# Layer 0 experts on 192 dense tokens and 64 gathered ones, stored key one-hots, modulation rows on four column groups

**Profiler page.** How to read it: one execution, slowest core, us unless ns; L and a number is a source line. 1 busy time by engine, 2 the same in 40 slices (tenths; PEclk the granted TensorE clock), 3 DMA queues, 4 the chain that set the end, 5 groups by cost and what they waited for, 6 DMA issues and landing times.

```text
span 2135.4 us, 31126 instructions; the slowest of 8 cores (2119.4 to 2135.4 us)
## 1 busy us (share of the span) xinstructions
PE 1904.1 (89%) x12208; PEld 1417.2 (66%) x12208; DVE 1440.5 (67%) x3211; ACT 670.8 (31%) x1286; POOL 777.2 (36%) x347
## 2 busy tenths in 40 slices
PE   4999889999989899999999999999997987775986
PEld 1824478888674488888888888888895854422332
DVE  3852745554358899999999999999744954164433
ACT  2412522223152144344334444333444411110000
POOL 0500031222061045555555555555443501104552
PEclk8986789999799789999999999999998998786998
DMA  9541200000455424444444444444456330336994
GB/s 297 178 172 52 79 1 1 1 1 11 158 195 200 159 80 158 159 158 158 155 151 151 153 150 153 157 159 158 163 193 200 119 119 0 150 126 212 333 321 161
DMA packets 35795, 304.34 MB, mean 143 GB/s; under 512 B 5869, under 2 KB 6638, under 8 KB 20546
## 3 DMA queue, kind: packets, MB, share of 16 engines
q1 hardware_dynamic: 20018, 244.67, 32.2%
q0 software_dynamic: 15632, 57.66, 8.4%
HBM read 301.75 MB, written 0.57 MB: 142 GB/s over the span
## 4 chain that ended last, share of the span: by engine, by line
PE 51%; DVE 17%; POOL 11%; ACT 9%; DMA 7%; issue 4%; SPq 0%; DVEq 0%; ACTq 0%; POOLq 0%
PE psum L973 16%; POOL vs L519 10%; PE psum L804 7%; PE psum L583 5%; DMA ring<-in_u_rows,shared 5%; DVE shared L1757 5%; PE psum L630 3%; ACT vs L2240 3%; DMA ring<-in_stream 2%; PE psum L638 2%; ACT us L2221 2%; PE psum L1100 2%; PE psum L1171 1%; PE psum L1228 1%; ACT shared L2243 1%
## 5 line engine op out<-in xcount | busy, mean ns | idle before, releaser
L519 POOL TENSOR_TENSOR vs<-ring,vs 128x1024 fp32r<-128x1024 f32 x128 | 476.3, 3721 | 486.2 <-ACT vs L2240 486.2
L973 PE MATMUL psum<-vs,gs 128*128 128x512 f32 x1536 | 403.7, 400 | 19.2 <-POOL vs L519 19.2
L973 PE MATMUL psum<-xs,us 128*128 128x256 f32 x3072 | 415.9, 286 | 0.6 <-ACT wd L2228 0.6
L973 PEld LDWEIGHTS psum<-xs,us 128*128 128x128 f32 x3072 | 394.5, 192 | 11.1 <-issue 0.6
L973 PEld LDWEIGHTS psum<-vs,gs 128*128 128x128 f32 x1536 | 272.9, 189 | 73.7 <-POOL vs L519 27.6
L1757 DVE TENSOR_TENSOR shared<-shared,wd 128x256 f32<-128x256 f32 x128 | 224.7, 1756 | 75.8 <-ACT shared L2243 75.8
L583 PE MATMUL psum<-ring,condT 128*1 128x512 f32 x352 | 170.4, 644 | 21.4 <-DMA ring<-in_stream 21.1
L1717 DVE TENSOR_TENSOR ohA<-rep,shared 128x1024 bf16<-128x1024 bf16 x256 | 174.2, 681 | 0.0
L1735 DVE TENSOR_TENSOR us<-ring,us 128x1024 fp32r<-128x1024 f32 x128 | 155.7, 1216 | 7.5 <-ACT us L2221 7.4
L1926 DVE SCALAR_TENSOR_TENSOR arena<-ring,psum 128x1024 f32<-128x1024 f32 x52 | 63.5, 1221 | 110.5 <-DMA ring<-in_u_rows,shared 96.7
L2240 ACT ACTIVATE vs<-ring 128x1024 fp32r<-128x1024 f32 x128 | 134.3, 1049 | 3.9 <-PE psum L973 3.8
(11 more groups left out here) (453 smaller groups left out, 2753.8 us busy)
## 6 DMA issues: line engine op xcount, KB each, us to landing
ring<-in_stream SPq DMA_DIRECT2D x114, 2048.0 KB, 9.5
ring<-in_dft SPq DMA_DIRECT2D x1, 2048.0 KB, 8.2
arena<-in_filter POOLq DMA_DIRECT2D x1, 1216.0 KB, 15.8
x<-in_x SPq DMA_DIRECT2D x1, 1024.0 KB, 20.3
shared<-in_masks SPq DMA_DIRECT2D x1, 1024.0 KB
arena<-in_window POOLq DMA_DIRECT2D x1, 1024.0 KB, 24.4
ring<-in_u_rows,shared POOLq DMA_INDIRECT x52
ring<-in_v_rows,shared POOLq DMA_INDIRECT x52
```

The lines of the kernel that those rows point to most:

```text
L519: nc.gpsimd.tensor_tensor(vs[:, n % 2, 1, :], table(JOB[("uv", 0)], n)[1], vs[:, n % 2, 0, :].bitcast(F32), ALU.subtract).then_inc(s("v_lo ...
L973: ins = mm(out, a[ka], b[kb], start=start and n == 0, stop=stop and n == 2, skip_group_check=True)
```

**Starting point.**

| | us |
|---|---|
| median of three runs | 2142.28 |
| profiled execution, its own time | 2137.18 |
| span of its slowest core (8 cores: 2119.4 to 2135.4) | 2135.4 |
| TensorE matmul busy | 1904.1 (89%) |
| VectorE busy | 1440.5 (67%) |
| GpSimd busy | 777.2 (36%) |
| ScalarE busy | 670.8 (31%) |

**Reference program.**

```python
def peer_ffn(h, w_q, sub_keys, u_tab, v_tab):
    def blk(xb):
        q = (xb @ w_q).reshape(TOKEN_BLOCK, PEER_HEADS, 2, PEER_DKEY // 2)
        s = jnp.einsum('thpd,hpnd->thpn', q, sub_keys).astype(jnp.float32)
        s1, i1 = lax.top_k(s[:, :, 0], PEER_TOPK)
        s2, i2 = lax.top_k(s[:, :, 1], PEER_TOPK)
        ...
        top_s, pos = lax.top_k(cand, PEER_TOPK)
        idx = jnp.take_along_axis(cidx, pos, axis=-1)          # 16 of 16384 rows, per token and head
        g = jax.nn.softmax(top_s, axis=-1).astype(xb.dtype)
        act = jax.nn.gelu(jnp.einsum('thkd,td->thk', u_tab[idx], xb))
        return jnp.einsum('thk,thkd->td', g * act, v_tab[idx])
...
ms = jnp.split(silu(c) @ w_mod[li] + b_mod[li], 6)             # 12 rows of 512 columns per layer, 1024 deep
xs = xs + ms[5] * peer_ffn(modulate(rmsnorm(xs, norm_g[li, 1]), ms[3], ms[4]), *pp)
```

**Modification.** The first 192 tokens stay dense; the last 64 take 64 sets of 128 picked rows of U and of V by indirect DMA, with the dot products on VectorE, gelu, gate and scaling on ScalarE, and the sum on GpSimd. The gathers use the third ring slot; the dense stream uses the other two as four half slots of 1 MB. One matmul now covers both halves of the activations (384 columns), VectorE sums the two, and the two low halves of `gs` share stationary tiles with the 64 dense tokens of the second tile. `wd` is stored with the tokens innermost, and the key one-hots `ohA` of the 24 groups are made once and kept. A modulation row has its eight products on four column groups of 32 with a stationary operand of 32 equal columns, and a product with a vector of quarters brings it into columns; all four first jobs are done so, and the four `mod0c` jobs run after `mod0b` instead of just before the scans.

```diff
+DENSE = 192
+SPARSE = T - DENSE
+SIDE = DENSE - P
+assert SPARSE == SIDE == P // 2
+PICKS = SIDES // 2 * TOPK
+ROWSETS = SPARSE * PICKS // P
+NG = DENSE // BUILD
+HALF = SLOT // 2
...
+        s_gate, s_dot, s_gelu, s_weight = (shared[:, 2752 + ROWSETS * n:2752 + ROWSETS * (n + 1)] for n in range(4))
+        s_row = shared[:, 3008:3008 + ROWSETS].bitcast(U32)
+        s_out = shared[:, 3328:3328 + D]
...
-        wd = sb("wd", [P, 2, T, SLICE])
+        wd = sb("wd", [P, 2, SLICE, DENSE])
+        ohA_a = sb("ohA_a", [P, 4, QUADS, P, QUAD], BF16)
...
+        s_u, s_v = ([ring[:, RING - 1, D * (2 * m + n):D * (2 * m + n + 1)] for n in range(2)] for m in range(2))
...
+                if j == UV_END:
+                    for n in range(P):
+                        if n < 4:
+                            sp.wait_ge(s("slot_used"), TURN[UV_BEFORE[n // 2]] + 1)
+                        else:
+                            sp.wait_ge(s("u_lo"), n - 3)
+                            sp.wait_ge(s("v_lo"), n - 3)
+                        sp.dma_start(half_slot(n), io["uv"][n]).then_inc(s("uv_landed%d" % (n % 4)), 16)
...
+            def gather_u(q):
+                if q >= 2:
+                    pool.wait_ge(s("s_dotted"), q - 1)
+                pool.indirect_dma_start(s_u[q % 2], None, io["u_rows0"],
+                                        bass.IndirectOffsetOnAxis(ap=s_row[:, q:q + 1], axis=0)
+                                        ).then_inc(s("s_u_landed%d" % (q % 2)), 16)
...
             for n in range(P):
                 pool.wait_ge(s("v_hi"), n + 1)
-                nc.gpsimd.tensor_tensor(vs[:, n % 2, 1, :], table(JOB[("uv", 0)], n)[1],
-                                        vs[:, n % 2, 0, :].bitcast(F32), ALU.subtract).then_inc(s("v_lo"), 1)
+                nc.gpsimd.tensor_tensor(vs[:, n % 2, 1, :], table(n)[1], vs[:, n % 2, 0, :].bitcast(F32),
+                                        ALU.subtract).then_inc(s("v_lo"), 1)
+                q = n // 2
+                if n % 2 == 0 and q + 2 < ROWSETS:
+                    gather_u(q + 2)
+                if n % 2 == 1:
+                    pool.wait_ge(s("s_scaled"), q + 1)
+                    at_least(pool, "s_added", q)
+                    nc.gpsimd.tensor_tensor(s_out, s_out, s_v[q % 2], ALU.add).then_inc(s("s_added"), 1)
+                    if q + 2 < ROWSETS:
+                        gather_v(q + 2)
...
-                for k in range(KD):
-                    ins = mm(b[0:1, :], condT[:, k:k + 1], w[:, k, :], start=k == 0, stop=k == KD - 1)
-                    if k == 0 and job in ASIDE and n > 0:
-                        ins.then_inc(s("aside_used"), 1)
-                    if k == 0 and job not in ASIDE and stage != "mod0":
-                        hand_back(ins)
+                for half in range(2):
+                    for j in range(4):
+                        k = 4 * half + j
+                        ins = mm(b[32 * j:32 * j + 32, :], condB[:, k, :], w[:, k, :], start=half == 0, stop=half == 1)
+                        if k == 0 and job not in ASIDE and job > 0 and job != UV_END:
+                            hand_back(ins)
                 full(ins, g)
...
-                    ins = nc.tensor.transpose(b[:, m:m + 1], mod_rows[n % 2][:, m * P:(m + 1) * P], ident[0:1, 0:1])
-                    if m == 0 and n == count - 1 and MOD_JOB[stage] in ASIDE:
-                        ins.then_inc(s("aside_used"), 1)
-                    if m == 0 and stage == "mod0":
+                    ins = mm(b[:, m:m + 1], mod_rows[n % 2][:, m * P:(m + 1) * P], quarters[:], start=True, stop=True)
...
             adaln_jobs("mod0b")
+            adaln_jobs("mod0c")
...
+            b = bank_free(pe, "spread0", 0)
+            full(mm(b[:, 0:3 * PICKS].rearrange("p (n c) -> p n c", n=3), twice[P - SPARSE:P, :],
+                    picking[0].pick[P - SPARSE:P, :, :], start=True, stop=True), 0)
+            for h in range(2):
+                b = bank_free(pe, "spread0", 4 + 2 * h)
+                for k in range(4):
+                    for e in range(2):
+                        ins = mm(b[SPARSE * e:SPARSE * (e + 1), k * P:(k + 1) * P], hT[:, 4 * h + k, DENSE:T], ident[:],
+                                 start=True, stop=True)
+                full(ins, 4 + 2 * h)
...
-            def products(out, a, b, start, stop, used=False):
-
-                for n, (ka, kb) in enumerate(((0, 0), (0, 1), (1, 0))):
-                    ins = mm(out, a[ka], b[kb], start=start and n == 0, stop=stop and n == 2, skip_group_check=True)
-                    if used and n == 0:
-                        hand_back(ins)
-                return ins
-
-            def v_tile(n, t, start=False, stop=False, used=False):
+            def u_product(n, groups):
+
+                h = psum[:, HBANK[n % 2], 0:2 * DENSE].rearrange("p (c t) -> p c t", c=2)
+                for k in range(KD):
+                    u_hi, u_lo = (us[:, n % 2, a, k * P:(k + 1) * P] for a in range(2))
+                    mm(h, u_hi, xs[:, :, k, 0:DENSE], start=k == 0, stop=False, skip_group_check=True)
+                    ins = mm(h[:, 0], u_lo, xs[:, 0, k, 0:DENSE], start=False, stop=k == KD - 1, skip_group_check=True)
+                    if k == KD // 2 - 1 and groups:
+                        group(groups[0])
+                ins.then_inc(s("h_ready"), 1)
+
+            def v_whole_tile(n):
+                g_hi, g_lo = gs[:, n % 2, 0:P], gs[:, n % 2, DENSE + SIDE:2 * DENSE]
                 for h in range(2):
-                    ins = products(psum[:, 2 * t + h, :], [gs[:, n % 2, a, t * P:(t + 1) * P] for a in range(2)],
-                                   [vs[:, n % 2, b, 512 * h:512 * h + 512] for b in range(2)],
-                                   start, stop, used and h == 0)
-                    if stop:
-                        full(ins, 2 * t + h)
+                    v_hi, v_lo = (vs[:, n % 2, a, 512 * h:512 * h + 512] for a in range(2))
+                    out = psum[:, h, :]
+                    mm(out, g_hi, v_hi, start=n == 0, stop=False, skip_group_check=True)
+                    mm(out, g_hi, v_lo, start=False, stop=False, skip_group_check=True)
+                    ins = mm(out, g_lo, v_hi, start=False, stop=n == P - 1, skip_group_check=True)
+                    if n == P - 1:
+                        full(ins, h)
+
+            def v_side_tile(n):
+                for h in range(2):
+                    v_hi, v_lo = (vs[:, n % 2, a, 512 * h:512 * h + 512] for a in range(2))
+                    mm(psum[:, 2 + h, :], gs[:, n % 2, P:DENSE + SIDE], v_hi, start=n == 0, stop=n == P - 1,
+                       skip_group_check=True)
+                    ins = mm(psum[0:SIDE, 2 + h, :], gs[:, n % 2, P:DENSE], v_lo, start=False, stop=n == P - 1,
+                             skip_group_check=True)
...
-                build = n < P - SLICE
-                g = NG + PER_STEP * n
+                groups = step_groups(n)
                 pe.wait_ge(s("u_lo"), n + 1)
-                at_least(pe, "gelu_done", n - 1)
-                for k in range(KD):
-                    ins = products(psum[:, HBANK[n % 2], 0:T], [us[:, n % 2, a, k * P:(k + 1) * P] for a in range(2)],
-                                   [xs[:, b, k, :] for b in range(2)], k == 0, k == KD - 1)
-                    if k == KD // 2 - 1 and build:
-                        group(g)
-                ins.then_inc(s("h_ready"), 1)
+                at_least(pe, "h_summed", n - 1)
+                u_product(n, groups)
                 if n > 0:
                     v_waits(n - 1)
-                for t in range(TILES):
-                    used = t == 1 and n % 2 == 1 and n < P - 1
-                    if used:
-                        pe.wait_ge(s("v_lo"), n + 1)
-                    if n > 0:
-                        ins = v_tile(n - 1, t, start=n == 1, used=used)
-                        if t == TILES - 1:
-                            ins.then_inc(s("v_done"), 1)
-                    if build and t == 0:
-                        group(g + 1)
+                    v_whole_tile(n - 1)
+                if len(groups) > 1:
+                    group(groups[1])
+                if n > 0:
+                    v_side_tile(n - 1).then_inc(s("v_done"), 1)
             v_waits(P - 1)
-            for t in range(TILES):
-                v_tile(P - 1, t, stop=True)
+            v_whole_tile(P - 1)
+            v_side_tile(P - 1)
+            pe.wait_ge(s("h_summed"), P)
+            pe.wait_ge(s("joined_ready"), 1)
+            pe.wait_ge(s("side_copied"), 1)
+            pe.wait_ge(s("s_added"), ROWSETS)
+            for h in range(2):
+                b = bank_free(pe, "join0", 4 + h)
+                mm(b, joined[:, SIDE:SIDE + P], side_out[:, 512 * h:512 * h + 512], start=True, stop=False)
+                full(mm(b, joined[:, 0:P], s_out[:, 512 * h:512 * h + 512], start=False, stop=True), 4 + h)
...
-            for n in range(2):
-
```

(184 more changed lines are left out.)

138 lines of the change are left out of this document (92 added, 46 removed), and 2 rows, old and new, of the table STAGES.

**Forecast.** TensorE was taken to bound the dense expert stage. In us, 2142 - 167 (products) - 12 (first gate build) + 25 (waits) - 45 (modulation rows) + 12 (spreading and joining) = 1955, range 1885 to 2045.

**Outcome.** Slower: a run takes 6.5% more time than it did.

The kernel after took 2281.47 us (median of four runs, 2279.32 to 2286.55) against 2142.46 us (median of four, 2137.41 to 2246.83): a ratio of 1.0655, with a 95% interval of 1.0631 to 1.0679.

A forecast was written before the change was run, and what follows sets the result against it.

The forecast's parts named there:

- The products: Dense stage: wider U products, fewer gate groups; a step of 5.45 us, 4.6 at the end, about 167 us saved.
- GpSimd's load: Dense loop: GpSimd needs 4.8 us a step at 2.41 us an operation and hides; at 3.90 us, 7.05 us.
- The term for waits: Dense stage: waits coming from GpSimd take 25 us off the gain.
- The slow rival: Dense loop bound by GpSimd at 7.05 us or more, late gathers, modulation rows load-bound: about 2190 us; slower 0.06.
- The modulation rows: All stages: a row drops from over 7 to about 2 us on TensorE; limited by loads, only 45 us gained.
- spreading and joining the gathered tokens: Work added for the gathered tokens, costing about 12 us.
- The first gate build: First build of gates in the dense stage: 24 groups instead of 32, about 12 us saved.

**Why the prediction missed.**

**What happened.** The kernel became 6.5% slower, 2281 against 2142 us, where 1955 us with a range of 1885 to 2045 us was forecast. The main cause is the addition of gathered V rows on GpSimd. GpSimd operations that read SBUF and VectorE operations with two SBUF operands ran one after the other in every trace of this case, and with 64 additions of 2.5 us in the dense loop VectorE waited for about 5.8 of the 15.6 us of a pair of steps, 2.2 us behind the addition and the rest behind the subtractions around it. With that addition cut to 8 of 1024 columns the kernel took 2060 us, less than the kernel before; with fills of nearly the same length in its place it took 2125 us; and an addition of the same size put into the kernel before, which has no gathers, made it 5.5% slower (2257 us in its profiled run, against 2139 us). So about 140 to 150 of the 221 us that the addition costs are owed to its reading SBUF beside VectorE, and the rest comes with the time that it takes in GpSimd's queue.

A slower TensorE is not the cause. Its granted clock changed from pair to pair of steps in the kernel after, and from 861 to 1595 us the pairs at 1.00 took 15.58 to 15.60 us, pairs at 0.78 took 15.60 to 15.65 us.

The Trainium skill, page "SBUF — State Buffer", section "SBUF: two separate sides", says that the two engines share a pair of ports under an exclusive lock held for a whole instruction: a VectorE operation takes it in a two-port mode, or, against a GpSimd operation that reads SBUF, with two SBUF inputs. The traces agree: with the additions, ends of waiting operations lie 0.09 to 0.21 us behind GpSimd's end, reads of PSUM pass at 0.55 us, and beside a fill a one-hot takes 0.21 us.

**The products: right where gates are built.** The prediction put a building step at 5.45 us of TensorE by the wider products and fewer gate groups. With the work on the 64 gathered tokens left out (124 of 128 gathers gone, dots, scalings and additions on 8 columns) it measured 5.41 us, TensorE busy 99.5%, and the whole kernel 1996 us. The dense stage then was 158.6 us shorter than before, against 167 forecast. At the end of the stage, without building, a step took 5.4 us where 4.6 was forecast. Waits for GpSimd are in the chain there too (an 8-column dot takes 1.90 us, until GpSimd's end), but what sets the step was not tried.

**GpSimd's load: the step that failed.** The term for waits was put at 25 us. It measured 289 us: from the first to the last subtraction the kernel after took 976.3 us, and 687.4 us with the work on the gathered tokens left out. The prediction read the 3.90 us subtractions of the kernel before as a clash with one strided product on VectorE, which would go once it was contiguous, and so counted GpSimd as 4.8 us a step that hides behind TensorE. The short durations came, 2.41 us, but the time did not vanish: it moved to VectorE's operations, 0.22 us ones that took 2.43. The kernel before shows what lay behind its subtraction from 1504.43 to 1508.33 us:

```profile
1504.53 0.41 DVE L1721 TENSOR_TENSOR ohB<-ohE,shared 128x192 bf16<-128x192 bf16 x2
1504.87 1.21 DVE L1735 TENSOR_TENSOR us<-ring,us 128x1024 fp32r<-128x1024 f32 x1
```

The 3.90 us before were 2.41 us of work and 1.5 us of waiting for VectorE's 1.21 us subtraction and a one-hot product, and the slow gate product of 2.01 us waited in turn until 0.46 us after GpSimd's end. The two engines' times had to be added, not compared with TensorE one by one. Per pair of steps of the kernel after that sum is 2 x 2.41 + 2.50 on GpSimd, 2 x 1.22 + 1.21 for the U halves and the dot, and about 3.6 us of short two-operand work on VectorE (three one-hots and their products, two gate products, two pairs of low halves), 14.6 us, where 15.6 were measured and TensorE needs 10.8. The sum is an estimate: the same count gives 12.4 us for the kernel with the addition on 8 columns, where 11.9 were measured.

**The slow rival: right in its engine, wrong in its form.** The way to a slower kernel that the prediction named had GpSimd stay at 3.90 us an operation and bound the loop at 7.05 us a step or more, with late gathers, about 2190 us. The loop took 7.81 us with GpSimd at 2.4 to 2.5 us and gathers that landed in time: with 124 of 128 gathers left out the time fell by only 24 us, to 2257 us. Its chance, 0.06, was far too small for something that only a guess about the strided product spoke against.

**The modulation rows: 45 us forecast, none came.** The row itself was foreseen: from over 7 us to about 2 us on TensorE. It fell from 7.03 to 1.92 us where the granted clock was 1.00, and all rows together from 170.4 us for 22 to 65.8 us for 24. But not the kernel. The fences show rows of the kernel before, the last two just ahead of the scans, and then of the kernel after, the first two behind the attention's projections, in the timeline. The rows of 8.56 us ran at a granted clock of 0.81, that of 3.64 us at 0.50.

```profile
113.41 7.03 PE L583 MATMUL psum<-ring,condT 128*1 128x512 f32 x16
...
256.53 8.56 PE L583 MATMUL psum<-ring,condT 128*1 128x512 f32 x16 [1.12 <-DMA ring<-in_stream]
...
266.20 8.56 PE L583 MATMUL psum<-ring,condT 128*1 128x512 f32 x16 [0.75 <-DMA ring<-in_stream]
...
275.85 2.23 POOL L493 MEMSET ring<- 128x2560 f32 x1 [8.40 <-PE psum L597]
```

```profile
151.62 3.44 PE L676 MATMUL psum<-ring,condB 128*32 128x512 f32 x16 [1.65 <-DMA ring<-in_stream]
159.35 3.64 PE L676 MATMUL psum<-ring,condB 128*32 128x512 f32 x16 [4.29 <-DMA ring<-in_stream]
...
275.81 2.23 POOL L555 MEMSET arena<- 128x2560 f32 x1 [97.68 <-DVE arena L1584]
...
588.17 1.92 PE L676 MATMUL psum<-ring,condB 128*32 128x512 f32 x16
```

Ahead of the scans the rows now wait for their loads (4.29 us ahead of one) and come every 6 to 8 us, as the prediction had said of a job of 2 MB. And the clearing of scan memory, which the scans need, started at 275.85 us behind the last row before and at 275.81 us behind VectorE's L1584 now. The four rows that were moved had filled time in which VectorE was at work; placed earlier they delayed it (the VectorE operation at this point released GpSimd at 265.2 us before, at 275.8 us now) as much as their absence saved, and the first scan product starts at 280.9 us, as before at 281.0. That both effects cancel is read from the traces; no run took the move alone. The stretch behind the dense stage became 8.3 us longer; 12 us were put down for spreading and joining the gathered tokens.

**The first gate build: 12 us forecast, less than none came.** Gate products span 725.4 to 760.7 us before and 727.8 to about 766 us after, although 24 groups are built instead of 32. Two of the 24 kept one-hots lie scattered in the spare columns of the token buffer, and their writes take 4.7 us where the others take 0.68; TensorE stood idle over 4 us ahead of the products of each. The timeline of the kernel after:

```profile
754.40 0.69 DVE L1831 TENSOR_TENSOR row<-rep,shared 128x1024 bf16<-128x1024 bf16 x1
...
755.55 4.74 DVE L1831 TENSOR_TENSOR arena<-rep,shared 128x1024 bf16<-128x1024 bf16 x1
...
760.56 4.70 DVE L1831 TENSOR_TENSOR arena<-rep,shared 128x1024 bf16<-128x1024 bf16 x1
```

**What to carry to other kernels.**

Where VectorE and GpSimd both do two-operand work in SBUF, add their times before calling GpSimd's idle time free: the kernel before had GpSimd idle 2.9 us of every 6.8 us step, and an addition of 2.3 us in every second step made its dense stage 121 us longer. The duration that was sometimes 2.4 and sometimes 3.9 us for one shape was a wait inside the instruction; look at which operations of the other engine run within it and end with it before putting such a duration down to a layout. A product that takes 1.92 instead of 7.03 us gained nothing where its load or VectorE's chain ended last.

**What the runs showed of the hardware.**

- A waiting instruction is recorded as a long one on either engine: with VectorE first GpSimd's subtraction took 3.90 us, with GpSimd first a 0.22 us one-hot took 2.43 us, and a dot on 8 columns, 0.16 us at its shortest, took 1.43, until GpSimd's end. Busy shares of VectorE (93% from 900 to 1400 us in the kernel after) so hold waits.
- GpSimd fills of SBUF (1.38 and 0.95 us) did not hold VectorE's two-operand work up: one-hots within them took 0.21 us.
- TensorE's granted clock from 900 to 1400 us was 0.84 in the kernel after, between its two levels of 1.2 and 2.4 GHz, where TensorE was busy 410.54 us, and 1.00 with the work on the gathered tokens left out, where it was busy 497.56 us. In the kernel after a pair of steps took 15.6 us either way, in pairs whose V products ran at 0.23 us spacing and in pairs where they ran at 0.43.
- Four column groups of 32 brought a modulation row, eight float32 products of 512 columns, from 7.03 to 1.92 us at a granted clock of 1.00. At lower ones it took 8.56 us before (0.81) and 3.64 us after (0.50).
